# Splitting stage B of a token-mixing layer in two, and interleaving the first two tiles

## The chip, the cores and the metric

The kernel runs on the 8 cores of one Trainium2 chip. Every core runs the same program on its own part of the data; no core waits for another. The metric is the device time of the slowest core, in microseconds (us). The cores form two dies of four (0 to 3 and 4 to 7).

## What is computed

One layer of a streaming encoder on 4 prompt streams of 8192 positions and 32 sample streams of 64, 1024 channels wide. With h = rmsnorm(x), one projection `h @ w_in` of 4608 columns gives seven pieces: a, g_a, u, v, g_b (512 columns each) and r_a, r_b (1024 each). Then

```
pa  = (trailing-window mean of a, windows 2/4/8/16) - a;   pa = (pa @ w_pool per group) * pool_scale
y_a = (silu(g_a) * pa) @ w_a
vh  = layernorm(v);   z = W_s vh + b_s inside each chunk
y_b = (silu(g_b) * u * z) @ w_b
y   = rmsnorm(x + (sigmoid(r_a)*y_a + sigmoid(r_b)*y_b) @ w_o)
```

The outputs are y, the last 15 rows of a for every stream, and vh for the sample streams.

## The kernel before

Each core has 17 tiles of 256 positions: tiles 0 to 15 are half a prompt stream, tile 16 is four sample streams. All weights are cast to bf16 on their way into SBUF by DMAs that POOL issues at the start, in this order: `Win` in blocks of 512 columns (a, g_a, then w_pool, then v, g_b, u, r_a twice, r_b twice), `Wa`, `Wb`, `Wo`. They stay there.

A tile goes through three stages, each a run of matmuls on PE whose PSUM results ACT and DVE take up.

- **A** (`stage_A`): a and g_a, four column pairs ("pb" in the code: two 128-column blocks of 256 positions each, one PSUM bank); then the pooling sums on DVE (L369, L381).
- **B** (`stage_B`), in this order on PE: v (L572, two banks), g_b (2), u (2), r_a (4), the w_pool product ("Wp", L634, 2), the chunk product ("WT", L652, 2), r_b (4), `fa @ Wa` (4), `s_bf @ Wb` (4). ACT takes the sigmoids of r_a (L620) and r_b (L670); DVE takes u (L608), Wp into `fa` (L640, four operations, two for each bank), WT into `sga` and `s_bf` (L660, L664), the products of Wa and Wb (L677, L687) and their sum `mg`.
- **C** (`stage_C`): `mg @ Wo` (L716, 4 banks), residual (L720), final RMSNorm (L725 on ACT, L729 on DVE), store of y.

The loop issues B(t), A(t+1), C(t). Inside B(t), after u, stands the preparation of the next tile's input, `xprep_tile(t+1)`: squares on ACT (L294), a scale factor over DVE and POOL (L284, L286), the normalised bf16 tile `xn` on DVE (L297), and then its transposition into `hT`, for tile 1 on PE (L319, copied out by ACT in L323), from tile 2 on by DMA. The load of that tile is issued at the head of B(t) and goes into the x buffer that C(t-1) has just finished with (two x buffers), so it waits for the store of y(t-1).

**What sets the order.** `Sched.add` appends each operation to its engine's list; each engine runs its list strictly in program order. A dependency becomes a semaphore wait on the waiting engine. PSUM has 8 banks, handed out by `next_ps` in a fixed rotation: the k-th bank asked for is the one of request k-8, and the first matmul into it waits until every reader of that earlier use has finished. That wait stops PE, and with it all that stands behind it. At tile 0, between r_a and Wp, stands `setup_spatial`, the one-time preparation of the chunk matrices (four banks; PE L473 and L485, ACT L476, DVE L478 and L490).

Of the kernel before, what the change touches and what calls it, by code (L numbers as in the profile page):

```python
# [7 lines left out]
F32 = mybir.dt.float32  # L8
BF16 = mybir.dt.bfloat16
ALU = mybir.AluOpType  # L10
AF = mybir.ActivationFunctionType

P = 128
# [102 lines left out]
def build_program(NT):  # L116
# [33 lines left out]
    with ExitStack() as st:  # L150
        def sb(name, shape, dt):
            return st.enter_context(nc.sbuf_tensor(name, list(shape), dt))
# [18 lines left out]
        cols = sb("cols", [P, 16], F32)  # L171
        invc = sb("invc", [P, 4, H], F32)
        dA = sb("dA", [P, 4, H], F32)
        stats = sb("stats", [P, 512], F32)
        xb = [sb("xb%d" % i, [P, NSUB, D], F32) for i in range(2)]
        xn = [sb("xn%d" % i, [P, D], BF16) for i in range(2)]
        hT = [sb("hT%d" % i, [P, 8, T], BF16) for i in range(2)]
# [10 lines left out]
        n_buf = sb("n_buf", [P, NSUB, DP], BF16)  # L188
        sgb = sb("sgb", [P, 4, T], F32)
        s_bf = sb("s_bf", [P, 4, T], BF16)  # L190
        tmpc = sb("tmpc", [P, H], F32)
        cptb = sb("cptb", [64, 512], F32)

# [11 lines left out]
        bsr_p = mgf[:, 0:512].rearrange("p (g i) -> p g i", g=4)  # L205
        bsr_s = mgf[:, 512:1024].rearrange("p (g i) -> p g i", g=4)
        srb_flat = srb[:, :, :].rearrange("p a b -> p (a b)")
        stp = srb_flat[0:H, 0:512]
        sga_flat = sga[:, :, :].rearrange("p a b -> p (a b)")
        pA_flat = pA[:, :, :].rearrange("p a b -> p (a b)")  # L210
        pB_flat = pB[:, :, :].rearrange("p a b -> p (a b)")
# [10 lines left out]
        stat_ctr = [0]  # L222

        def stat(n=1):
            slot = stat_ctr[0] % 64
            stat_ctr[0] += 1
            return stats[:, slot * 8:slot * 8 + n], ("stat", slot)

# [9 lines left out]
        def dma(eng, out, in_, reads, writes, sem, name=""):  # L238
            if sem[0] in "cw":
                uniq[0] += 1  # L240
                sem = "%s_%d" % (sem, uniq[0])
            return S.add(eng, lambda e, o=out, i=in_: e.dma_start(out=o, in_=i), reads=reads, writes=writes,
                         dma=sem, name=name)
# [58 lines left out]
        def xprep_tile(ti):  # L302
            b = ti % 2
            for s in range(NSUB):
                xprep_sub(xb[b][:, s, :], ("xb", b, s), s)
# [28 lines left out]
        def proj_pb(col0, rhs_of_kc, nk, wkeys, lhs_of, rkeys):  # L334
            bank, bk = next_ps()

            def mm(e):
                ins = None
                for h in range(2):
                    for kc in range(nk):  # L340
                        ins = e.matmul(out=bank[:, h * T:(h + 1) * T], lhsT=lhs_of(kc, col0 + h * P),  # L341
                                       rhs=rhs_of_kc(kc), start=(kc == 0), stop=(kc == nk - 1))
                return ins
            S.add("pe", mm, list(wkeys) + list(rkeys), [bk])
            return bank, bk

        def win_pb(b, col0):
            return proj_pb(col0, lambda kc: hT[b][:, kc, :], 8, [("Win", col0 // 512)],
                           lambda kc, c: Win[:, kc, c:c + P], [("hT", b, 0), ("hT", b, 1)])

        def bank3(bank):
            return bank[:, :].rearrange("p (h t) -> p h t", h=2)
# [42 lines left out]
        def state_out(src_of_g, dst_rows, sem):  # L395
            bank, bk = next_ps()

            def tr(e):
                ins = None
                for g in range(4):  # L400
                    ins = e.transpose(out=bank[0:H, g * P:(g + 1) * P], in_=src_of_g(g), identity=identf[:, :])
                return ins
            S.add("pe", tr, ["a_buf", "identf"], [bk])
            S.add("act", lambda e: e.activation(out=stp, in_=bank[0:H, :], func=AF.Copy), [bk], [("srb", 0)])
            return dma("sp", dst_rows, srb_flat[1:H, 0:512], [("srb", 0)], [], sem, "state")

        out_ops = []

# [142 lines left out]
                dma("sp", lnb_row, lnb_d.partition_broadcast(P), [], ["pB"], "c")  # L551


        def stage_B(ti):
            kind, i = tiles[ti]
            sample = kind == "s"
            b = ti % 2
# [1 line left out]
            B2 = B2s if sample else B2p  # L559
            WT = WTs if sample else WTp  # L560

            if ti + 1 < NTT:
                load_x(ti + 1)

            ln_defer = []
# [44 lines left out]
                    op=ALU.mult), [bk, ("sgb", pb)], [("sgb", pb)])  # L610

            ln_finish()
            if ti + 1 < NTT:
                xprep_tile(ti + 1)
                if ti + 1 >= N_PE_TR:
                    transposes_tile(ti + 1)

            for pb in range(4):
                bank, bk = win_pb(b, C_RA + pb * 256)
                S.add("act", lambda e, pb=pb, bank=bank: e.activation(  # L620
                    out=sra[:, 2 * pb:2 * pb + 2, :], in_=bank3(bank), func=AF.Sigmoid),
                    [bk], [("sra", pb)])

            if ti == 0:
                setup_spatial()
# [1 line left out]
            for pb in range(2):  # L627
                bank, bk = next_ps()

                def mmp(e, pb=pb, bank=bank):  # L630
                    ins = None
                    for h in range(2):
                        g = 2 * pb + h
                        ins = e.matmul(out=bank[:, h * T:(h + 1) * T], lhsT=Wp[:, g, :], rhs=pa[:, g, :],  # L634
                                       start=True, stop=True)
                    return ins
                S.add("pe", mmp, ["Wp", ("pa", 2 * pb), ("pa", 2 * pb + 1)], [bk])
                for h in range(2):
                    g = 2 * pb + h
                    S.add("dve", lambda e, g=g, h=h, bank=bank: e.scalar_tensor_tensor(  # L640
                        out=fa[:, g, :], in0=bank[:, h * T:(h + 1) * T], scalar=psc_col(g), in1=sga[:, g, :],
                        op0=ALU.mult, op1=ALU.mult), [bk, ("cols", 8 + g), ("sga", pb)], [("fa", g)])

            for pb in range(2):
                bank, bk = next_ps()

                def mms(e, pb=pb, bank=bank):
                    ins = None
                    for h in range(2):
                        g = 2 * pb + h  # L650
                        for s in range(NSUB):
                            ins = e.matmul(out=bank[:, h * T + s * P:h * T + (s + 1) * P],  # L652
                                           lhsT=n_buf[:, s, g * P:(g + 1) * P], rhs=WT[:, g, :],
                                           start=True, stop=True)
                    return ins
                S.add("pe", mms, [("WT", tag), ("n", 0), ("n", 1)], [bk])
                for h in range(2):
                    g = 2 * pb + h
                    for s in range(NSUB):
                        S.add("dve", lambda e, g=g, h=h, s=s, bank=bank: e.scalar_tensor_tensor(  # L660
                            out=sga[:, g, s * P:(s + 1) * P], in0=bank[:, h * T + s * P:h * T + (s + 1) * P],
                            scalar=lng_col(g), in1=B2[:, g, :], op0=ALU.mult, op1=ALU.add),
                            [bk, ("cols", g), ("B2", tag)], [("sga", pb)])
                S.add("dve", lambda e, pb=pb: e.tensor_tensor(  # L664
                    out=s_bf[:, 2 * pb:2 * pb + 2, :], in0=sga[:, 2 * pb:2 * pb + 2, :],
                    in1=sgb[:, 2 * pb:2 * pb + 2, :], op=ALU.mult), [("sga", pb), ("sgb", pb)], [("s", pb)])

            for pb in range(4):
                bank, bk = win_pb(b, C_RB + pb * 256)
# [2 lines left out]
                    [bk], [("srb", pb)])  # L672

            for pb in range(4):
                bank, bk = proj_pb(pb * 256, lambda kc: fa[:, kc, :], 4, ["Wa"],
                                   lambda kc, c: Wa[:, kc, c:c + P], [("fa", g) for g in range(4)])
                S.add("dve", lambda e, pb=pb, bank=bank: e.tensor_tensor(  # L677
                    out=sra[:, 2 * pb:2 * pb + 2, :], in0=bank3(bank), in1=sra[:, 2 * pb:2 * pb + 2, :],
                    op=ALU.mult), [bk, ("sra", pb)], [("sra", pb)])

            if ti + 1 < NTT and ti + 1 < N_PE_TR:
                transposes_tile_pe(ti + 1)

            for pb in range(4):
                bank, bk = proj_pb(pb * 256, lambda kc: s_bf[:, kc, :], 4, ["Wb"],
                                   lambda kc, c: Wb[:, kc, c:c + P], [("s", 0), ("s", 1)])
                S.add("dve", lambda e, pb=pb, bank=bank: e.tensor_tensor(  # L687
                    out=srb[:, 2 * pb:2 * pb + 2, :], in0=bank3(bank), in1=srb[:, 2 * pb:2 * pb + 2, :],
                    op=ALU.mult), [bk, ("srb", pb)], [("srb", pb)])
                if pb >= 1:  # L690
                    q = pb - 1
                    S.add("dve", lambda e, q=q: e.tensor_tensor(
                        out=mg[:, 2 * q:2 * q + 2, :], in0=sra[:, 2 * q:2 * q + 2, :],
                        in1=srb[:, 2 * q:2 * q + 2, :], op=ALU.add), [("sra", q), ("srb", q)], [("mg", q)])
# [39 lines left out]


        stage_A(0)
        for ti in range(NTT):
            stage_B(ti)
            if ti + 1 < NTT:
                stage_A(ti + 1)  # L740
            stage_C(ti)
# [96 lines left out]
```

How the kernel before makes its waits and increments, by code:

```python
    def emit_engine(self, eng_name, eng):  # L99
        seen = {}
        for op in self.ops[eng_name]:
            for d in op.deps:
                sem, val = d.token
                if seen.get(id(sem), 0) >= val:
                    continue
                seen[id(sem)] = val
                eng.wait_ge(sem, val)
            ins = op.emit(eng)
            if op.token is not None:
                if op.is_dma:
                    ins.then_inc(op.token[0], 16)
                else:
                    ins.then_inc(op.token[0], 1)
```

## Time and profile before

| | |
|---|---|
| time, median of 2 runs | 894.78 us (894.38 to 895.17) |
| profiled execution, its own time | 893.52 us |
| span of its slowest core (core 2) | 892.0 us; the eight cores 881.0 to 892.0 us |
| busy on core 2 | PE 812.3 us (91%), DVE 526.5 us (59%), ACT 292.5 us (33%), POOL 68.2 us (8%) |
| granted TensorE clock, mean by core | 0.969 to 0.978 |

A row of the timeline gives the start in us from the span's start, the duration, the engine, the line, the operation with its tiles and the count of merged operations; in brackets, how long the engine stood idle before it and what released it. A matmul row's end is modelled and overlaps the next one's start by about 0.17 us, so starts are the better points to measure from. All times are of core 2 unless another core is named.

### The profile page before, as it was taken

What the parts mean: (1) busy time and instruction counts of PE and PEld (TensorE: products, weight loads), DVE (VectorE), ACT (ScalarE), POOL (GpSimd) and SP (SyncE); (2) the same over time, 40 slices, a digit from 0 to 9 for tenths busy, and PEclk for the clock granted to TensorE, in tenths of its full rate; (3) what the DMA queues carried; (4) which work ended last, traced back from release to release, by engine and by line L of the source; (5) the groups of instructions that cost most, each with busy time, mean ns of one, the idle gap of its engine ahead of it and who ended that gap; (6) DMA issues with size and microseconds to landing.
All of it is one profiled execution on the core that took longest, in us unless ns stands there. A gap on an engine that the chain in (4) does not pass through costs nothing.

```text
span 892.0 us, 18166 instructions; the slowest of 8 cores (881.0 to 892.0 us)
## 1 busy us (share of the span) xinstructions
PE 812.3 (91%) x6562; PEld 640.4 (72%) x6580; DVE 526.5 (59%) x1028; ACT 292.5 (33%) x460; POOL 68.2 (8%) x121
## 2 busy tenths in 40 slices
PE   0544899999999999999999999999999999899994
PEld 0423768787877878786868686868687878768682
DVE  2131466757575848475767666675657575747554
ACT  2112234242524243333333333424242425223431
POOL 6000001010101010000000000000010101000000
PEclk9867899999999999999999999999999999989998
DMA  9989914030302022212121121203040403021111
GB/s 155 174 134 166 157 32 119 1 119 1 113 7 102 18 95 25 95 25 96 25 81 39 53 67 48 73 27 94 1 119 1 117 4 102 18 92 30 33 69 47
DMA packets 58964, 61.90 MB, mean 69 GB/s; under 512 B 37223, under 2 KB 47079, under 8 KB 58878
## 3 DMA queue, kind: packets, MB, share of 16 engines
q1 hardware_dynamic: 46750, 46.95, 18.7%
q0 software_dynamic: 12128, 13.80, 10.7%
q8 instruction: 54, 0.88, 0.4%
q14 instruction: 32, 0.26, 0.1%
HBM read 48.17 MB, written 18.50 MB: 75 GB/s over the span
## 4 chain that ended last, share of the span: by engine, by line
PE 80%; DMA 9%; issue 3%; ACT 2%; DVE 2%; another core or an unknown queue 2%; POOL 1%; POOLq 0%; DVEq 0%; ACTq 0%; SPq 0%
PE ps L341 60%; PE ps L716 13%; DMA Win<-w_in 6%; PE ps L572 5%; DMA xb<-xp 2%; DMA yp<-xb 1%; POOL stats L286 1%; DVE xb L729 1%; PE ps L634 1%; ACT mg L725 1%; PE ps L652 1%; ACT xn L294 1%; ACT sra L620 0%; ACT L620 0%
## 5 line engine op out<-in xcount | busy, mean ns | idle before, releaser
L341 PE MATMUL ps<-hT,Win 128*128 128x256 bf16 x4352 | 493.4, 276 | 31.9 <-DMA Win<-w_in 26.3
L341 PEld LDWEIGHTS ps<-hT,Win 128*128 128x128 bf16 x4352 | 428.6, 99 | 92.1 <-issue 34.9
L716 PE MATMUL ps<-Wo,mg 128*128 128x512 bf16 x527 | 120.0, 387 | 4.4 <-DVE mg L695 3.2
L286 POOL TENSOR_TENSOR stats<-stats,cols 128x1 f32<-128x1 f32 (+1 forms) x103 | 56.4, 548 | 817.9 <-DVE stats L284 817.9
L716 PEld LDWEIGHTS ps<-Wo,mg 128*128 128x128 bf16 x544 | 54.0, 100 | 67.0 <-issue 8.6
L720 DVE TENSOR_TENSOR xb<-ps,xb 128x512 f32<-128x512 f32 x68 | 47.0, 691 | 49.5 <-PE ps L716 48.1
L725 ACT ACTIVATE mg<-xb 128x1024 bf16<-128x1024 f32 x34 | 35.9, 1057 | 114.4 <-PE ps L716 112.8
L572 PE MATMUL ps<-Win,hT 128*128 128x512 bf16 x271 | 63.7, 390 | 9.0 <-DMA Win<-w_in 9.0
L536 ACT ACTIVATE a_buf<-ps 128x512 f32<-128x512 f32 x34 | 20.3, 597 | 143.2 <-PE ps L341 143.2
L297 DVE SCALAR_TENSOR_TENSOR xn<-xb,stats,g_row 128x1024 bf16<-128x1024 f32 (+1 forms) x35 | 45.0, 1284 | 37.8 <-POOL stats L286 37.8
L670 ACT ACTIVATE srb<-ps 128x512 f32<-128x512 f32 x68 | 40.6, 597 | 75.7 <-PE ps L341 74.6
L341 PE MATMUL ps<-fa,Wa 128*128 128x256 bf16 x544 | 62.2, 273 | 0.0
L341 PE MATMUL ps<-s_bf,Wb 128*128 128x256 bf16 x544 | 62.2, 273 | 0.0
L284 DVE TENSOR_SCALAR stats<-stats 128x1 f32<-128x1 f32 (+1 forms) x103 | 15.6, 151 | 77.0 <-ACT xn L294 65.2
L729 DVE SCALAR_TENSOR_TENSOR xb<-xb,stats,fg_row 128x1024 f32<-128x1024 f32 x34 | 43.7, 1284 | 28.4 <-POOL stats L286 28.4
L572 PEld LDWEIGHTS ps<-Win,hT 128*128 128x128 bf16 x272 | 27.2, 100 | 42.6 <-issue 12.3
L341 PEld LDWEIGHTS ps<-fa,Wa 128*128 128x128 bf16 x544 | 53.2, 98 | 6.2
L341 PEld LDWEIGHTS ps<-s_bf,Wb 128*128 128x128 bf16 x544 | 53.3, 98 | 6.1
L294 ACT ACTIVATE xn<-xb 128x1024 bf16<-128x1024 f32 (+1 forms) x35 | 36.7, 1048 | 60.7 <-DMA xb<-xp 57.4
L677 DVE TENSOR_TENSOR sra<-ps,sra 128x512 f32<-128x512 f32 x68 | 47.0, 692 | 15.7 <-PE ps L341 15.6
L687 DVE TENSOR_TENSOR srb<-ps,srb 128x512 f32<-128x512 f32 x68 | 46.7, 687 | 7.1 <-PE ps L341 7.1
L660 DVE SCALAR_TENSOR_TENSOR sga<-ps,cols,B2p 128x128 f32<-128x128 f32 x128 | 44.6, 349 | 10.0
(78 smaller groups left out, 498.7 us busy)
## 6 DMA issues: line engine op xcount, KB each, us to landing
xb<-xp SPq DMA_DIRECT2D x16, 1024.0 KB, 5.1
yp<-xb SPq DMA_DIRECT2D x32, 512.0 KB, 2.8
Win<-w_in POOLq DMA_DIRECT2D x9, 1024.0 KB, 67.9
Wo<-w_o POOLq DMA_DIRECT2D x1, 2048.0 KB, 111.2
Wa<-w_a POOLq DMA_DIRECT2D x1, 1024.0 KB, 96.7
Wb<-w_b POOLq DMA_DIRECT2D x1, 1024.0 KB, 101.0
xb<-xs SPq DMA_DIRECT2D x1, 1024.0 KB, 5.5
ys<-xb SPq DMA_DIRECT2D x2, 512.0 KB, 2.7
```

The costliest lines, as they stand in the source:

```text
L286: S.add("pool", lambda e: e.tensor_tensor(out=rs[0:nparts, :], in0=tt[0:nparts, :], in1=neghalf[0:nparts, :], op=ALU.pow), [ktt, ("cols", ...
L294: S.add("act", lambda e: e.activation(out=xn[s_idx][0:nparts, :], in_=xsrc, func=AF.Square, accum_out=ss[0:nparts, :]), [kx], [kss, kxn])
L297: S.add("dve", lambda e: e.scalar_tensor_tensor(out=xn[s_idx][0:nparts, :], in0=xsrc, scalar=rs[0:nparts, :], in1=g_row[0:nparts, :], op0= ...
L341: ins = e.matmul(out=bank[:, h * T:(h + 1) * T], lhsT=lhs_of(kc, col0 + h * P), rhs=rhs_of_kc(kc), start=(kc == 0), stop=(kc == nk - 1))
L572: ins = e.matmul(out=bank[:, :], lhsT=hT[b][:, kc, s * P:(s + 1) * P], rhs=Win[:, kc, C_V:C_V + 512], start=(kc == 0), stop=(kc == 7))
L660: S.add("dve", lambda e, g=g, h=h, s=s, bank=bank: e.scalar_tensor_tensor(out=sga[:, g, s * P:(s + 1) * P], in0=bank[:, h * T + s * P:h * ...
L677: S.add("dve", lambda e, pb=pb, bank=bank: e.tensor_tensor(out=sra[:, 2 * pb:2 * pb + 2, :], in0=bank3(bank), in1=sra[:, 2 * pb:2 * pb + 2 ...
L687: S.add("dve", lambda e, pb=pb, bank=bank: e.tensor_tensor(out=srb[:, 2 * pb:2 * pb + 2, :], in0=bank3(bank), in1=srb[:, 2 * pb:2 * pb + 2 ...
L716: ins = e.matmul(out=bank[:, :], lhsT=mg[:, kc, s * P:(s + 1) * P], rhs=Wo[:, kc, h * 512:(h + 1) * 512], start=(kc == 0), stop=(kc == 7))
L720: S.add("dve", lambda e, s=s, h=h, bank=bank: e.tensor_tensor(out=xb[b][:, s, h * 512:(h + 1) * 512], in0=bank[:, :], in1=xb[b][:, s, h * ...
L725: S.add("act", lambda e, s=s, ss2=ss2: e.activation(out=mg[:, 4 * s:4 * s + 4, :].rearrange("p a b -> p (a b)"), in_=xb[b][:, s, :], func= ...
L729: S.add("dve", lambda e, s=s, rs2=rs2: e.scalar_tensor_tensor(out=xb[b][:, s, :], in0=xb[b][:, s, :], scalar=rs2, in1=fg_row[:, :], op0=AL ...
```

## The change

`stage_B` becomes `stage_B1` (v, g_b, u, next tile's preparation, one-time setup, Wp, WT) and `stage_B2` (r_a, r_b, Wa, Wb, `mg`). So in every tile r_a now comes behind Wp and WT instead of ahead of them. Tile 1 gets its own `fa2` and `sbf2`. The first tiles are issued as A(0), B1(0), transposes of tile 1 on PE, A(1), B1(1), B2(0), C(0), load of tile 2, B2(1) with the preparation of tile 2 inside it between Wa and Wb, A(2), C(1); from tile 2 on the loop issues B1(t), B2(t), A(t+1), C(t). The ring of small statistics slots is halved (32 for 64), and the 15-row state output is staged in `sra` instead of `srb`.

```diff
-        stats = sb("stats", [P, 512], F32)
+        stats = sb("stats", [P, 256], F32)
+        fa2 = sb("fa2", [P, 4, T], BF16)
+        sbf2 = sb("sbf2", [P, 4, T], BF16)
-        stp = srb_flat[0:H, 0:512]
+        stp = sra_flat[0:H, 0:512]
-            slot = stat_ctr[0] % 64
+            slot = stat_ctr[0] % 32
...
-        def stage_B(ti):
+        def stage_B1(ti, next_x=True):
+            fa_t, kfa = (fa2, 'fa2') if ti == 1 else (fa, 'fa')
+            sbf_t, ks = (sbf2, 's2') if ti == 1 else (s_bf, 's')
-            if ti + 1 < NTT:
+            if next_x and ti + 1 < NTT:
                 load_x(ti + 1)
...
             ln_finish()
-            if ti + 1 < NTT:
+            if next_x and ti + 1 < NTT:
                 xprep_tile(ti + 1)
                 if ti + 1 >= N_PE_TR:
                     transposes_tile(ti + 1)
-
-            for pb in range(4):
-                bank, bk = win_pb(b, C_RA + pb * 256)
-                S.add("act", lambda e, pb=pb, bank=bank: e.activation(
-                    out=sra[:, 2 * pb:2 * pb + 2, :], in_=bank3(bank), func=AF.Sigmoid),
-                    [bk], [("sra", pb)])
 
             if ti == 0:
                 setup_spatial()
...
+        def stage_B2(ti, pe_tr=True, mid_hook=None):
...
+            for pb in range(4):
+                bank, bk = win_pb(b, C_RA + pb * 256)
+                S.add("act", lambda e, pb=pb, bank=bank: e.activation(
+                    out=sra[:, 2 * pb:2 * pb + 2, :], in_=bank3(bank), func=AF.Sigmoid),
+                    [bk], [("sra", pb)])
 
             for pb in range(4):
                 bank, bk = win_pb(b, C_RB + pb * 256)
...
-            if ti + 1 < NTT and ti + 1 < N_PE_TR:
+            if pe_tr and ti + 1 < NTT and ti + 1 < N_PE_TR:
                 transposes_tile_pe(ti + 1)
 
+            if mid_hook is not None:
+                mid_hook()
+
             for pb in range(4):
...
         stage_A(0)
-        for ti in range(NTT):
-            stage_B(ti)
+        if NTT >= 3:
+            stage_B1(0)
+            if 1 < N_PE_TR:
+                transposes_tile_pe(1)
+            stage_A(1)
+            stage_B1(1, next_x=False)
+            stage_B2(0, pe_tr=False)
+            stage_C(0)
+            load_x(2)
+
+            def prep2():
+                xprep_tile(2)
+                if 2 >= N_PE_TR:
+                    transposes_tile(2)
+                else:
+                    transposes_tile_pe(2)
+            stage_B2(1, pe_tr=False, mid_hook=prep2)
+            stage_A(2)
+            stage_C(1)
+            first = 2
+        else:
+            first = 0
+        for ti in range(first, NTT):
+            stage_B1(ti)
+            stage_B2(ti)
             if ti + 1 < NTT:
                 stage_A(ti + 1)
             stage_C(ti)
```

## Rows read from the trace of the kernel before

**Rows 1.** The page: busy us, share of the span, instructions, by engine.
```profile
PE 812.3 (91%) x6562; PEld 640.4 (72%) x6580; DVE 526.5 (59%) x1028; ACT 292.5 (33%) x460; POOL 68.2 (8%) x121
```

**Rows 2.** Timeline of PE in the warm-up: u(0), setup, Wp, WT, r_b(0), C(0), A(2).
```profile
74.60 5.62 PE L341 MATMUL ps<-hT,Win 128*128 128x256 bf16 x32 [12.36 <-DMA Win<-w_in]
...
96.22 0.60 PE L473 MATMUL ps<-identf,srb 128*128 128x128 f32 x4
...
101.19 0.60 PE L634 MATMUL ps<-pa,Wp 128*128 128x256 bf16 x4
...
102.08 7.15 PE L341 MATMUL ps<-hT,Win 128*128 128x256 bf16 x64
...
124.28 6.85 PE L716 MATMUL ps<-Wo,mg 128*128 128x512 bf16 x31 [0.18 <-issue]
...
163.25 7.15 PE L341 MATMUL ps<-hT,Win 128*128 128x256 bf16 x64
```

**Rows 3.** Timeline of DVE and ACT in the warm-up: xprep(1), chunk setup, copy into hT.
```profile
81.00 0.14 DVE L284 TENSOR_SCALAR stats<-stats 128x1 f32<-128x1 f32 x1
...
84.10 1.28 DVE L297 SCALAR_TENSOR_TENSOR xn<-xb,stats,g_row 128x1024 bf16<-128x1024 f32 x1 [0.81 <-POOL stats L286]
...
99.09 1.72 DVE L490 SCALAR_TENSOR_TENSOR B2p<-ps,cols,mg 128x128 f32<-128x128 f32 x4 [0.99 <-PE ps L485]
...
113.26 1.94 ACT L323 ACTIVATE hT<-ps 128x1024 bf16<-128x1024 bf16 x2 [3.23 <-PE ps L319]
```

**Rows 4.** Timeline of tile 2 on PE: v; g_b with u and r_a; r_b.
```profile
177.14 3.62 PE L572 MATMUL ps<-Win,hT 128*128 128x512 bf16 x16
...
180.59 14.14 PE L341 MATMUL ps<-hT,Win 128*128 128x256 bf16 x128
...
195.45 7.15 PE L341 MATMUL ps<-hT,Win 128*128 128x256 bf16 x64
```

**Rows 5.** The same tile on ACT and DVE: squares of tile 3, its xn, fa, sga.
```profile
190.82 1.06 ACT L294 ACTIVATE xn<-xb 128x1024 bf16<-128x1024 f32 x1 [2.57 <-DMA xb<-xp]
...
195.63 1.28 DVE L297 SCALAR_TENSOR_TENSOR xn<-xb,stats,g_row 128x1024 bf16<-128x1024 f32 x1 [1.20 <-POOL stats L286]
196.83 1.66 DVE L640 SCALAR_TENSOR_TENSOR fa<-ps,cols,sga 128x256 bf16<-128x256 f32 x4
...
198.40 1.71 DVE L660 SCALAR_TENSOR_TENSOR sga<-ps,cols,B2p 128x128 f32<-128x128 f32 x4
```

**Rows 6.** Timeline of tile 15 (v on PE, fa on DVE), the last of the fourteen.
```profile
789.57 3.62 PE L572 MATMUL ps<-Win,hT 128*128 128x512 bf16 x16
...
809.77 1.65 DVE L640 SCALAR_TENSOR_TENSOR fa<-ps,cols,sga 128x256 bf16<-128x256 f32 x4
```

**Rows 7.** Waits of PE, whole span: total us, times, longest.
```profile
PE ps L341 <- ACT sra L620: 4.5, 6, 1.6
```

**Rows 8.** Timeline of tile 16: g_b, u and three of r_a; the held fourth; r_b.
```profile
841.90 12.39 PE L341 MATMUL ps<-hT,Win 128*128 128x256 bf16 x112
...
854.89 1.91 PE L341 MATMUL ps<-hT,Win 128*128 128x256 bf16 x16 [0.60 <-ACT pA L593]
...
857.52 7.15 PE L341 MATMUL ps<-hT,Win 128*128 128x256 bf16 x64
```

**Rows 9.** Timeline of PE on core 5: r_b of tile 6.
```profile
382.70 8.81 PE L341 MATMUL ps<-hT,Win 128*128 128x256 bf16 x64 [2.41 <-ACT sra L620]
```

**Rows 10.** The same on core 1.
```profile
376.98 7.15 PE L341 MATMUL ps<-hT,Win 128*128 128x256 bf16 x64 [1.92 <-ACT sra L620]
```

**Rows 11.** Timeline of core 2: C(16), released by the last mg.
```profile
874.90 8.08 PE L716 MATMUL ps<-Wo,mg 128*128 128x512 bf16 x31 [3.24 <-DVE mg L695]
```

**Rows 12.** Granted clock on core 5 around rows 9: window, busy by engine, PEclk, DMA.
```profile
385.00:391.00 6.00, 6.00 (x48) 5.02 (x46) 5.16 (x13) 1.80 (x3) 0.00 (x0) 0.83 0.52 73
```

**Rows 13.** DMA issues: count, KB each, median us from issue to landing.
```profile
hT<-xn SPq DMA_TRANSPOSE x30, 3.3
spp<-srb SPq DMA_DIRECT2D x1, 30.0 KB, 1.6
```

More of the change, by code:

```diff
@@ L207, in build_program @@
         srb_flat = srb[:, :, :].rearrange("p a b -> p (a b)")
-        stp = srb_flat[0:H, 0:512]
+        sra_flat = sra[:, :, :].rearrange("p a b -> p (a b)")
+        stp = sra_flat[0:H, 0:512]
         sga_flat = sga[:, :, :].rearrange("p a b -> p (a b)")
@@ L403, in state_out @@
             S.add("pe", tr, ["a_buf", "identf"], [bk])
-            S.add("act", lambda e: e.activation(out=stp, in_=bank[0:H, :], func=AF.Copy), [bk], [("srb", 0)])
-            return dma("sp", dst_rows, srb_flat[1:H, 0:512], [("srb", 0)], [], sem, "state")
+            S.add("act", lambda e: e.activation(out=stp, in_=bank[0:H, :], func=AF.Copy), [bk], [("sra", 0)])
+            return dma("sp", dst_rows, sra_flat[1:H, 0:512], [("sra", 0)], [], sem, "state")
         out_ops = []
@@ L640, in stage_B @@
                     S.add("dve", lambda e, g=g, h=h, bank=bank: e.scalar_tensor_tensor(
-                        out=fa[:, g, :], in0=bank[:, h * T:(h + 1) * T], scalar=psc_col(g), in1=sga[:, g, :],
-                        op0=ALU.mult, op1=ALU.mult), [bk, ("cols", 8 + g), ("sga", pb)], [("fa", g)])
+                        out=fa_t[:, g, :], in0=bank[:, h * T:(h + 1) * T], scalar=psc_col(g), in1=sga[:, g, :],
+                        op0=ALU.mult, op1=ALU.mult), [bk, ("cols", 8 + g), ("sga", pb)], [(kfa, g)])
             for pb in range(2):
@@ L664, in stage_B @@
                 S.add("dve", lambda e, pb=pb: e.tensor_tensor(
-                    out=s_bf[:, 2 * pb:2 * pb + 2, :], in0=sga[:, 2 * pb:2 * pb + 2, :],
-                    in1=sgb[:, 2 * pb:2 * pb + 2, :], op=ALU.mult), [("sga", pb), ("sgb", pb)], [("s", pb)])
+                    out=sbf_t[:, 2 * pb:2 * pb + 2, :], in0=sga[:, 2 * pb:2 * pb + 2, :],
+                    in1=sgb[:, 2 * pb:2 * pb + 2, :], op=ALU.mult), [("sga", pb), ("sgb", pb)], [(ks, pb)])
+        def stage_B2(ti, pe_tr=True, mid_hook=None):
+            kind, i = tiles[ti]
+            sample = kind == "s"
+            b = ti % 2
+            tag = "s" if sample else "p"
+            B2 = B2s if sample else B2p
+            WT = WTs if sample else WTp
+            fa_t, kfa = (fa2, 'fa2') if ti == 1 else (fa, 'fa')
+            sbf_t, ks = (sbf2, 's2') if ti == 1 else (s_bf, 's')
+            for pb in range(4):
[3 more added lines that the diff above has]
+                    [bk], [("sra", pb)])
             for pb in range(4):
@@ L674, in stage_B @@
             for pb in range(4):
-                bank, bk = proj_pb(pb * 256, lambda kc: fa[:, kc, :], 4, ["Wa"],
-                                   lambda kc, c: Wa[:, kc, c:c + P], [("fa", g) for g in range(4)])
+                bank, bk = proj_pb(pb * 256, lambda kc: fa_t[:, kc, :], 4, ["Wa"],
+                                   lambda kc, c: Wa[:, kc, c:c + P], [(kfa, g) for g in range(4)])
                 S.add("dve", lambda e, pb=pb, bank=bank: e.tensor_tensor(
@@ L679, in stage_B @@
                     op=ALU.mult), [bk, ("sra", pb)], [("sra", pb)])
-            if ti + 1 < NTT and ti + 1 < N_PE_TR:
+            if pe_tr and ti + 1 < NTT and ti + 1 < N_PE_TR:
                 transposes_tile_pe(ti + 1)
+            if mid_hook is not None:
+                mid_hook()
             for pb in range(4):
-                bank, bk = proj_pb(pb * 256, lambda kc: s_bf[:, kc, :], 4, ["Wb"],
-                                   lambda kc, c: Wb[:, kc, c:c + P], [("s", 0), ("s", 1)])
+                bank, bk = proj_pb(pb * 256, lambda kc: sbf_t[:, kc, :], 4, ["Wb"],
+                                   lambda kc, c: Wb[:, kc, c:c + P], [(ks, 0), (ks, 1)])
                 S.add("dve", lambda e, pb=pb, bank=bank: e.tensor_tensor(
```

## The prediction

> **What bounds the kernel now.** I read the page first: PE is busy 91% of the span, DVE 59% [rows 1]. Then the PE timeline, which has two regimes. In the warm-up PE waits for weights: u of tile 0 starts after 12.36 us of idling and ends at 80.22; r_b of tile 0 starts at 102.08 [rows 2]. From C(0) at 124.28 on, PE runs without holes. So I looked at one steady tile on PE [rows 4] and at what DVE and ACT do beside it [rows 5]; then at PE's waits [rows 7], which say what PE is nearest to waiting for. The reader should see two things: the holes that the change aims at lie between 80 and 102 us, and in steady state DVE is late behind the next tile's load without PE minding.
>
> **Why DVE is late.** Tile 2: v starts on PE at 177.14, which is when C(1) ends. C(1)'s result must be normalised, stored, and its buffer loaded again before the squares of tile 3 start at 190.82, released by the load; DVE makes xn until 196.91 and only then `fa` from 196.83, the first two (one bank of Wp) done by 196.83 + 1.66/2 = 197.66 [rows 4, 5]. That is 20.52 us after v's start, a time set by store and load and not by PE. r_b starts 195.45 - 177.14 = 18.31 us after v [rows 4]. So `fa` comes 2.2 us after r_b began, and nothing waits for it before Wa.
>
> **Steady tiles after the change.** PE's work per tile is the same; r_a only goes behind Wp and WT. What moves is the bank rotation. Counting requests from v: before, v 0-1, g_b 2-3, u 4-5, r_a 6-9, Wp 10-11, WT 12-13, r_b 14-17: r_b's first bank was r_a's, freed by ACT's sigmoid. After: Wp 6-7, WT 8-9, r_a 10-13, r_b 14-17: r_b's first bank is that of Wp, freed by the two `fa` operations. The rotation binds in the trace of before: PE's r_b was held six times by the sigmoid of r_a, 4.5 us [rows 7], and in tile 16 the fourth r_a, request 9, by the reader of v's second bank, request 1 [rows 8]. The new wait stops PE, with all of r_b, Wa, Wb and A(t+1) behind it. DVE's order doesn't change: xprep stays ahead of `fa`.
>
> The price per tile is (fa pair done - v start) + 0.1 for the semaphore - 18.31. Tile 2 gives 2.3, tile 15 (809.77 + 0.83 - 789.57 = 21.03) gives 2.8 [rows 5, 6]; the same reading in all fourteen tiles that prepare a successor (2 to 15) adds up to 39.6 us. The old wait for the sigmoid goes: r_b started 6.1 us beyond fourteen times 18.31, 4.5 of it idle by [rows 7]. **Net +33.5 us.** The later banks are free in time: WT's first, `sga` done at 198.40 + 1.71 = 200.1, is asked for 3.5 us after r_b's start [rows 5]. WT right behind u may wait some 0.2 us for the layer norm; that disappears in the larger wait after it.
>
> **The clock.** A wait of 2.4 us on PE can cost more than itself. On core 5 r_b after 2.41 us of idling took 8.81 us where 7.15 is normal, with the granted clock at 0.83 in that stretch: part of it ran at 1.2 instead of 2.4 GHz, +1.66 us [rows 9, 12]. On core 1 the same after 1.92 us took 7.15 [rows 10]. The new idle gaps (the stalls less the 0.17 us overlap) are 2.0 to 3.9 us, mostly on the far side of these two. Bounds for each tile: 0 and 1.66. I take 1.1, two in three paying, nearer to rows 9, which most gaps resemble: +15 us. The Trainium skill (TensorE: Matmul & The Clock Gate, section "A second HAM failure mode: psum-queue depth-cycling") says that frequent short idling of PE while it cycles through PSUM banks makes the clock oscillate, and the re-warming is paid between bursts. By that page every gap would pay, 14 x 1.66 = 23 us instead of 15; rows 9 agree, rows 10 do not.
>
> **Tile 16.** Its v is also normalised in fp32 for an output; the second of these holds v's second bank until just before 854.89 [rows 8]. Before, that met the fourth r_a. After, WT's second bank is that one, ahead of all of r_a. u ends at 841.90 + 0.17 + 7.0 = 849.1, the second WT runs at 854.89, r_a follows from 855.1, r_b from 862.1 instead of 857.5 [rows 8]: +4.5, and 1.66 for the clock after such a gap: **+6**.
>
> **The warm-up**, against A(2) at 163.25 [rows 2], step by step from u(0)'s end at 80.22:
> - setup on PE takes 101.19 - 96.22 = 5.0, as before, to 85.2 [rows 2]. WT waits for DVE's cast, which stands behind xprep(1), done at 85.4 [rows 3]: WT ends at 86.4. The second transpose of tile 1 needs a bank that DVE's B2p frees (1.72, to 87.6), its copy takes 1.0 [rows 3]: A(1) starts at 89.5.
> - A(1) 7.0, B1(1) 11.3: 107.8. r_a, r_b of tile 0: 121.8. Wa, Wb: 128.8. Before, r_b of tile 0 ran from 102.08 and C(0) from 124.28 without waiting for a weight [rows 2], so none is waited for now.
> - C(0) now stands directly behind Wb(0). The only such place before is C(16): 3.24 us for the last `mg`, and 8.08 for C instead of 6.85 [rows 11]. C(0) runs from 132.1 to 140.2. B2(1) from there: r_a, r_b, Wa to 157.7, Wb to 161.2.
> - Tile 2's preparation now waits in DVE's queue behind the Wa products, done 0.85 after Wa. xprep takes 81.00 to 85.38, 4.4 [rows 3], the DMA transposes 3.3 [rows 13]: hT(2) is there at 166.2, and DVE has Wb's products behind xprep. The load of tile 2, queued on SP behind both stores, lands about 13.5 us after C(0)'s end, at 153.7, in time (the same distance as 177.3 to 190.82 [rows 4, 5]).
> - A(2) starts at 166.2, 2.8 later than before, after 5 us of idling, so +1.66: **+4.5**. The filled holes are given back at C(0) and at A(2). Bounds: -7 if neither costs anything, +8.
>
> **Nothing**: `fa2`, `sbf2` (other addresses); 32 statistics slots (a tile uses 22, so a slot comes back 1.45 tiles later, its readers long done); the state copy in `sra`, read by a 1.6 us DMA [rows 13] some 20 us before the next r_a. Uncovered, each would add one such DMA. POOL sees the same small operations.
>
> **Sum.** Profiled execution 893.52 (span 892.0; 1.3 under the median of 894.78): 893.5 + 33.5 + 15 + 6 + 4.5 = 952.5; the slowest of eight cores draws the dearer gaps, +1.5: **954 us**, +6.6%.
>
> **Rivals.**
> - *The bank wait, with the clock untouched*, as in rows 10: 893.5 + 33.5 + 4.5 + 3 = 934. For it: one gap of 1.92 paid nothing. Against: most new gaps are longer.
> - *Every gap pays*, as in rows 9: 893.5 + 33.5 + 23 + 6 + 4.5 = 960.5, up to 970 where gaps near 4 us pay more. For it: rows 9 is the nearest row to most gaps. Against: it is one row, and the shortest gaps lie at rows 10. It is what the section of the Trainium skill named above would make of this kernel.
> - *The bank wait bites in only some tiles*, because the store and load get shorter once the cores drift apart: half of 33.5, little clock: about 917.
> - *Not slower: no bank wait.* If the first `fa` pair is done before PE comes to r_b, the steady state is as before and only the warm-up counts: 893.5 - 7 = 886.5 to 893.5 + 10 (warm-up's and tile 16's costs) = 904. The point that decides is 18.3 us after v's start; all fourteen readings are at 20.2 to 22.3, so it would need a mistake of mine about the rotation, against which rows 7 and 8 speak. Even its best is under 1% faster.
>
> **Chances.** Forecast (some gaps pay) 0.54; clock untouched 0.17; every gap 0.16; some tiles only 0.05; no bank wait 0.08. The range 930 to 970 takes in the first three, their bounds and the warm-up's, and leaves out about 0.18. About 2% (18 us) is what a measurement of this kernel can tell from no change; only the last case and part of the one before lie within it: slower by over 2% 0.89, within 0.10, faster 0.01.
>
> **What would show it.** In the trace of after: PE's r_b matmuls waiting for DVE L640's successor in every tile from 2 on, 2 to 4 us each, some 38 us in all, and no more wait for the sigmoid; some r_b groups of 64 at 8 to 9 us; one 5 us gap in tile 16 ahead of r_a; gaps ahead of C(0) and A(2), with A(2) within 5 us of 163. If PE waits for nothing in the steady tiles, the bank count is wrong; if the waits are there and r_b keeps 7.15, the clock term is.

## The result and the profile after

The changed kernel takes 950.29 us (median of 11 runs) beside 895.44 for the kernel before (10 runs on the same chip), with a ratio of 1.0553, 95% interval 1.0501 to 1.0605. Forecast were 954 us, 930 to 970, and slower. Four of the eleven runs, and the profiled one, are disturbed (a die at a lower granted clock than the other, or a time over 1.5% above the fastest), so the ratio leaves them out (the median of the other seven is 944.59 us), and what follows is read on core 7, the slowest core of the undisturbed die (span 941.6 us; the same core had 889.2 before).

The page of the slowest core, as in [rows 1]:

```profile
span 960.4 us, 18182 instructions; the slowest of 8 cores (924.6 to 960.4 us)
PE 831.0 (87%) x6580; PEld 645.7 (67%) x6580; DVE 526.1 (55%) x1028; ACT 290.9 (30%) x458; POOL 68.2 (7%) x121
```

DVE and ACT do as much work as before; PE's share fell. PE's waits on core 7 (total us, times, longest), the answer to [rows 7]:

```profile
PE ps L344 <- DVE fa L640: 25.4, 14, 3.4
...
PE ps L652 <- ACT n_buf L595: 6.8, 11, 0.9
PE ps L344 <- DMA hT<-xn: 5.8, 1, 5.8
PE ps L737 <- DVE mg L716: 5.7, 2, 2.9
PE ps L488 <- ACT srb L479: 5.0, 2, 4.0
PE ps L652 <- ACT pA L599: 4.6, 1, 4.6
...
PE ps L652 <- DVE sgb L614: 2.3, 4, 0.6
```

The first line is the forecast wait, in fourteen tiles; the wait on the sigmoid is gone. Tile 2 of core 7, in order of time, the answer to [rows 4, 5]:

```profile
183.30 3.62 PE L578 MATMUL ps<-Win,hT 128*128 128x512 bf16 x16
...
193.74 0.60 PE L634 MATMUL ps<-pa,Wp 128*128 128x256 bf16 x4
...
194.79 0.61 PE L652 MATMUL ps<-WTp,n_buf 128*128 128x128 bf16 x8 [0.45 <-ACT n_buf L595]
195.23 7.15 PE L344 MATMUL ps<-hT,Win 128*128 128x256 bf16 x64
197.33 1.06 ACT L297 ACTIVATE xn<-xb 128x1024 bf16<-128x1024 f32 x1 [2.79 <-DMA xb<-xp]
...
201.80 1.28 DVE L300 SCALAR_TENSOR_TENSOR xn<-xb,stats,g_row 128x1024 bf16<-128x1024 f32 x1 [0.86 <-POOL stats L289]
...
203.00 1.66 DVE L640 SCALAR_TENSOR_TENSOR fa<-ps,cols,sga 128x256 bf16<-128x256 f32 x4
204.02 7.15 PE L344 MATMUL ps<-hT,Win 128*128 128x256 bf16 x64 [1.64 <-DVE fa L640]
```

r_a runs from 195.23; the load lands at 197.3, xn follows, `fa` starts at 203.00, and r_b starts when its first two operations are done, 20.7 us after v. Before it was 18.3. WT, too, now waits, 0.45 us for the layer norm.

Where the time went on core 7, by the starts of v in tiles 2 and 16 and the span's end (46.18 us is a tile without any wait, the shortest of before; what the fourteen take beyond it is called their excess below):

| stretch | before | after | difference |
|---|---|---|---|
| start to v of tile 2 | 176.85 | 183.30 | +6.5 |
| fourteen tiles, beyond 14 x 46.18 | 13.7 | 51.9 | +38.2 |
| v of tile 16 to the end | 52.1 | 59.9 | +7.8 |
| span | 889.2 | 941.6 | +52.4 |

The line of the fourteen tiles is made of the waits on `fa` (25.4), of WT (6.8 + 1.7; the fourth wait on `sgb` is tile 16's) and 6.0 of half clock (what r_b took beyond its 7.15 us), less 3.9 of sigmoid waits and 1.7 of half clock that went: 34.3. The other 4 us are the 0.17 us by which modelled ends overlap starts, at two dozen more waits.

### The profile page after: what moved, and what is told of

Same layout as the page of the kernel before. It is cut to its first block, busy times and chain, and to the rows that moved or that the text cites. A ratio compares the mean times of both kernels' runs of the same rounds, so it can differ in the third digit from the quotient of the medians.

```text
span 960.4 us, 18182 instructions; the slowest of 8 cores (924.6 to 960.4 us)
## 1 busy us (share of the span) xinstructions
PE 831.0 (87%) x6580; PEld 645.7 (67%) x6580; DVE 526.1 (55%) x1028; ACT 290.9 (30%) x458; POOL 68.2 (7%) x121
## 4 chain that ended last, share of the span: by engine, by line
PE 57%; DMA 13%; issue 11%; DVE 7%; POOL 4%; ACT 3%; SPq 3%; DVEq 0%; POOLq 0%; ACTq 0%
PE ps L344 42%; PE ps L737 13%; DMA xb<-xp 8%; POOL stats L289 4%; DMA yp<-xb 3%; SPq L245 3%; DMA srb<-w_s 2%; ACT mg L746 2%; DVE xb L750 2%; DVE fa L640 1%; DVE stats L287 1%; DVE stats L585 1%; PE ps L578 1%; ACT xn L297 1%; PE ps L652 1%
## 5 line engine op out<-in xcount | busy, mean ns | idle before, releaser
L344 PE MATMUL ps<-hT,Win 128*128 128x256 bf16 x4352 | 510.3, 280 | 62.4 <-DVE fa L640 35.2
L344 PEld LDWEIGHTS ps<-hT,Win 128*128 128x128 bf16 x4352 | 435.7, 101 | 131.8 <-issue 67.3
L737 PE MATMUL ps<-Wo,mg 128*128 128x512 bf16 x544 | 122.7, 384 | 5.7 <-DVE mg L716 5.7
L344 PE MATMUL ps<-s_bf,Wb 128*128 128x256 bf16 x512 | 58.5, 273 | 0.0
L578 PEld LDWEIGHTS ps<-Win,hT 128*128 128x128 bf16 x272 | 27.0, 100 | 45.9 <-issue 15.6
L344 PEld LDWEIGHTS ps<-s_bf,Wb 128*128 128x128 bf16 x512 | 50.1, 98 | 5.8
L660 DVE SCALAR_TENSOR_TENSOR sga<-ps,cols,B2p 128x128 f32<-128x128 f32 x128 | 44.6, 348 | 10.0
```

Of the source, the lines that this page charges most:

```text
L578: ins = e.matmul(out=bank[:, :], lhsT=hT[b][:, kc, s * P:(s + 1) * P], rhs=Win[:, kc, C_V:C_V + 512], start=(kc == 0), stop=(kc == 7))
L737: ins = e.matmul(out=bank[:, :], lhsT=mg[:, kc, s * P:(s + 1) * P], rhs=Wo[:, kc, h * 512:(h + 1) * 512], start=(kc == 0), stop=(kc == 7))
```

## The experiments

Theory A: r_b waits for Wp's bank, that for `fa`, that for the preparation, that for the load, that for the store. Theory B: the interleaved start costs the time. Theory C: DVE is late whatever PE asks for, and the wait only moves. All ratios are to the kernel before on the same chip.

**e1: the order alone.** The two first tiles one after the other again.

```diff
-        if NTT >= 3:
+        if NTT >= 99:
```

> Only the new order inside a tile (r_a behind Wp and WT) is kept; the first two tiles are issued one after the other as before. Theory A (r_b's first PSUM bank is now freed by DVE's fa, late behind the next tile's preparation): the loss stays, since all of it but the 4.5 us of the warm-up sits in tiles 2 to 16; tile 1 gains a 15th such wait of about 2 us. Time 950 - 4.5 + 2 = 945 to 950 us, PE waiting on fa 15 times. Theory B (the interleaved start costs the time, by late loads or a shifted store and load pattern): about 895 us.

Measured: 943.03 us, ratio 1.0516 (1.0457 to 1.0575). PE's wait on its slowest core:

```profile
PE ps L344 <- DVE fa L640: 30.2, 15, 3.6
```

Fifteen waits, and nearly all of the loss (2 us less than the 945 to 950 expected). Theory B falls as the main cause; what the start does cost is e2's to show.

**e2: the interleaving alone.** From tile 2 on r_a stands ahead of Wp and WT.

```diff
+            if ti >= 2:
+                ...   # r_a and its sigmoid, ahead of Wp
...
-            for pb in range(4):
-                bank, bk = win_pb(b, C_RA + pb * 256)
+            if not (ti >= 2):
+                for pb in range(4):
+                    bank, bk = win_pb(b, C_RA + pb * 256)
```

> Only the interleaved start is kept; from tile 2 on r_a stands ahead of Wp and WT again. Theory A: steady tiles as before, the start costs what its steps gave, +4.5 us: 895 + 4.5 = 900 us (895 to 905), A(2) starting 2 to 6 us later than before on the slowest core, no wait of r_b on fa. Theory B: 945 to 950 us.

Measured: 904.29 us, 1.0096 (1.0056 to 1.0135); no wait on `fa` on any core. The start costs 1%, at the upper edge of what was expected. On its slowest core:

```profile
PE ps L488 <- ACT srb L479: 6.7, 2, 5.7
...
PE ps L344 <- ACT sra L627: 4.7, 3, 2.1
```

The second line is the sigmoid wait of before. The first has grown from 1.8 in all and 0.9 at most: the one-time setup waits for ACT (e10).

**e3: the bank alone.**

```diff
+            if ti >= 2:
+                ps_ctr[0] -= 4
             for pb in range(4):
                 bank, bk = win_pb(b, C_RB + pb * 256)
```

> The new order everywhere; the one edit is that r_b from tile 2 on takes the four banks that r_a has just used instead of the next four of the rotation, so its first matmul waits for the sigmoid of r_a and not for fa. Theory A: no PE wait on fa in r_b; the sigmoid waits of before (some 6 us) return, and tile 16 keeps its wait of 5 us at WT: 895 + 4.5 + 6 = 905 us (900 to 912). Theory C (DVE's lateness itself is what PE pays, whichever bank is asked for): the wait moves to Wa or to a later bank and the time stays near 950 us.

Measured: 912.14 us, 1.0186 (1.0134 to 1.0239). A tile on its slowest core:

```profile
241.63 0.61 PE L652 MATMUL ps<-WTp,n_buf 128*128 128x128 bf16 x8 [0.57 <-ACT n_buf L595]
242.07 14.14 PE L344 MATMUL ps<-hT,Win 128*128 128x256 bf16 x128
```

r_a and r_b are one unbroken run of 128 matmuls, with order and DVE as in the changed kernel: the bank is the cause. The edit also moves the banks of all later requests by four; e4, which leaves the banks alone and moves their reader, takes the same wait away. What is left in a tile is WT's wait (0.57, some 0.7 us of the tile), which I had not carried into the 905; of the sigmoid waits that I had carried into it, 6 us, only 0 to 2.2 by core came back.

**e4: the preparation behind s_bf.**

```diff
-            if next_x and ti + 1 < NTT:
+            if not (ti >= 2) and next_x and ti + 1 < NTT:
                 xprep_tile(ti + 1)
...
+            if (ti >= 2) and next_x and ti + 1 < NTT:   # behind s_bf
+                xprep_tile(ti + 1)
```

> The new order and the new banks; from tile 2 on the preparation of the next tile's input is queued behind fa, sga and s_bf instead of ahead of them. Theory A: the bank of Wp is free long before r_b, so the wait on fa goes, and so does the old wait on the sigmoid: 895 + 4.5 (start) + 6 (tile 16) - 6 = 899 us (893 to 906). The transposes of the next tile are then due about 6 us ahead of its stage A. Theory C: the transposes come late and A(t+1) waits instead, 920 us or more.

Measured: 914.39 us, 1.0177 (1.0105 to 1.0248), 8 us above the expected range. The wait on `fa` and that on the sigmoid are both gone:

```profile
293.19 0.60 PE L634 MATMUL ps<-pa,Wp 128*128 128x256 bf16 x4
...
294.35 0.61 PE L652 MATMUL ps<-WTp,n_buf 128*128 128x128 bf16 x8 [0.56 <-ACT n_buf L595]
294.39 1.65 DVE L640 SCALAR_TENSOR_TENSOR fa<-ps,cols,sga 128x256 bf16<-128x256 f32 x4
294.79 14.14 PE L344 MATMUL ps<-hT,Win 128*128 128x256 bf16 x128
```

`fa` now starts 1.2 us after Wp does, and its first pair is done 12.65 us after v (mean of the fourteen tiles on all cores) instead of 21.0. The excess of the fourteen tiles is 16.6 to 18.3 us on all cores (before: 10.7 to 15.6), WT's wait again (8.5 us of idling on every core). The rest of the miss is the start: on this execution's slowest core the setup waited 7.2 us for ACT.

**e5: y stored from sra**, so that the load no longer waits for the store.

```diff
-                    out=xb[b][:, s, :], in0=xb[b][:, s, :], scalar=rs2, in1=fg_row[:, :],
+                    out=ysb, in0=xb[b][:, s, :], scalar=rs2, in1=fg_row[:, :],   # ysb: half of sra
```

> The changed kernel with its order and its banks as they are; the one edit is that stage C writes the normalised y into sra (idle at that time) and stores it from there, so the next load into the x buffer no longer waits for the store, 2.8 us. Theory A (r_b waits for fa, fa for the preparation, that for the load, that for the store): fa is done some 2.5 us earlier against PE, 17.7 to 19.8 us after v's start instead of 20.2 to 22.3; the wait on fa falls from 30 to 35 us to under 10 and with it most of the half-clock stretches: 905 to 920 us. Theory C (DVE is late by its own work, not by store and load): the wait on fa stays near 30 us, 943 us or more.

Measured: 924.9 us, 1.0312 (1.0257 to 1.0366). Tile 3 on core 2:

```profile
232.03 3.62 PE L578 MATMUL ps<-Win,hT 128*128 128x512 bf16 x16
...
238.63 0.39 SPq L245 DMA_DIRECT2D xb<-xp  x1
...
244.22 1.06 ACT L297 ACTIVATE xn<-xb 128x1024 bf16<-128x1024 f32 x1 [0.83 <-DMA xb<-xp]
...
250.19 1.65 DVE L640 SCALAR_TENSOR_TENSOR fa<-ps,cols,sga 128x256 bf16<-128x256 f32 x4
```

The load is issued 6.6 us after v instead of 8.9 (192.19 - 183.30 in tile 2 above), but now runs beside the store and takes 5.6 us instead of 5.1; `fa`'s first pair is done 19.0 us after v instead of 20.5. In the mean of all cores and steady tiles the load takes 6.2 us, in the kernel before 5.2, and the pair is done at 19.5 instead of 21.0. The wait on `fa` falls from 22 to 35 us to 3.5 to 10.7 by core. Store and load are links of the chain. The time is 5 us above what I expected: the gain in the chain is 1.5 and not 2.5, and WT's wait, 9.2 to 9.4 us on every core, has no term in the expectation.

**e6: the kernel before, preparation behind s_bf**: the edit of e4 in the old order.

> The kernel before, with one move: the preparation of the next tile's input is queued behind s_bf instead of ahead of r_a, on ACT, DVE and SP. Theory A: the sigmoids of r_a no longer stand behind the load, so the six or more waits of r_b on them (4 to 8 us per core) go and nothing else moves: 895 - 6 = 889 us (885 to 893). Theory C: the preparation is then too late for the next A, or the sigmoids of r_b stand behind it, and the time is 895 us or more.

Measured: 896.29 us, 0.9986 (0.9954 to 1.0018): nothing, where I expected 6 us. On its slowest core:

```profile
PE ps L341 <- DMA hT<-xn: 3.2, 5, 1.6
...
PE ps L341 <- DVE srb L688: 2.1, 4, 1.2
...
PE ps L341 <- ACT sra L616: 0.9, 1, 0.9
```

The sigmoid wait went, and A waits for the transposes and for Wb's banks instead. Here theory C holds: the preparation came too late.

**e7: the small parts** (32 slots, state rows in `sra`) in the kernel before.

> The kernel before with only the two small parts of the change: 32 statistics slots for 64 and the state output staged in sra. Theory A: no difference, 895 us (892 to 898). If slot reuse made engines wait, every tile would pay and the time would be above 900 us.

Measured: 898.65 us, 1.0019 (0.9986 to 1.0052). Nothing, as said (0.7 above the range, on a chip where the kernel before took 898.2).

**e8: what the theory would build.**

```diff
+        load_x(1)                       # right behind load_x(0)
...
-            stage_B1(1, next_x=False)
+            stage_B1(1, next_x=False, part='a')   # v, g_b
             stage_B2(0, pe_tr=False)
+            stage_B1(1, next_x=False, part='b')   # u, Wp, WT
```

with the old order and e6's place for the preparation from tile 2 on, e5's store, and tile 2 prepared between r_a(1) and r_b(1). The history rows of x, which stood in tile 1's buffer until then, go to `sra`.

> What the theory would build: from tile 2 on the old order with the late preparation of e6; y stored from sra; at the start the interleaving, with x of tile 1 loaded right behind tile 0, u, Wp and WT of tile 1 moved between Wb(0) and C(0) to cover the wait for mg, and tile 2 prepared between r_a(1) and r_b(1). Theory A: the steady gain of e6 (6 us) and an A(2) about 6 us earlier than before instead of 5 to 9 us later: 895 - 12 = 883 us (879 to 890). If the start cannot be filled because the weights themselves arrive too late, 889 us as e6.

Measured: 891.16 us, 0.9917 (0.988 to 0.9953), 1 us above the expected range. The start is filled: v of tile 2 starts at 164.0 to 176.0 us by core, before at 171.3 to 177.1. The steady gain failed as in e6 (4.4 us of waits for the transposes on the slowest core).

**e9: e8 with the preparation between Wp and WT**, and the prompt state rows transposed behind u of tile 15.

```diff
+            if (ti >= 2) and next_x and ti + 1 < NTT:   # behind fa, ahead of WT
+                xprep_tile(ti + 1)
...
+            if (not sample) and i == NT - 1:            # moved from A to B1, behind u
+                out_ops.append(state_out(lambda g: a_buf[:, g, T:T + H], spp_d[:, :], "st"))
```

> e8 with two more moves: the preparation of the next tile stands between Wp and WT (behind fa, ahead of sga) instead of behind s_bf, and the prompt state rows are transposed behind u of tile 15 instead of ahead of C(14). Theory A: the waits of A on the DMA transposes (4.4 us in e8) and the wait on the pooling ahead of the state rows (3.1 us and the half clock after it) go, nothing else moves: e8 less 6 us, a ratio of 0.985 to the kernel before (0.980 to 0.990). If DVE's preparation ahead of sga holds Wb or Wa instead, the ratio stays at 0.992 or above.

Measured: 881.75 us, 0.9823 (0.9785 to 0.9862): within the expected ratio, and 1.8% below the kernel before. The excess of the fourteen tiles is 7.1 to 7.2 us on every core; no wait for the transposes is left, and none on the pooling ahead of the state rows. The two moves were not run apart.

**e10: the changed kernel with x of tile 1 loaded early** (`load_x(1)` behind `load_x(0)`, the history rows in `sra` as in e8; one run).

> The changed kernel; the one edit is that x of tile 1 is loaded right behind x of tile 0, ahead of the small tables. Theory A (what held the first setup matmul on some cores, 7.2 and 10.4 us in e4 and e5, is ACT's squares of tile 1 waiting for that load, ahead of the setup's copy in ACT's order): that wait is 0.8 to 1.0 us on every core, as in the kernel before, and tile 2's v starts at most 183 us into the span; the waits on fa stay at 14, 20 to 35 us. If the setup is held by its own inputs, the wait stays on several cores.

Measured: 952.02 us. On each core no setup wait is longer than 1.1 us; core 7, the slowest:

```profile
PE ps L345 <- DVE fa L641: 32.5, 14, 3.9
...
PE ps L489 <- ACT srb L480: 1.8, 2, 0.9
```

v of tile 2 starts at 173.5 to 181.0 us, in the changed kernel at 174.5 to 189.1; the waits on `fa` are 23.1 to 32.5, and with them the time stays. So the setup was held by ACT's squares of tile 1, waiting for x ahead of the setup's copy.

**e11: the changed kernel with the old order in tile 16 alone** (e2's edit with `sample` as condition; one run).

> The changed kernel; the one edit is that tile 16 alone takes r_a ahead of Wp and WT again. Theory A: the wait of WT for the second fp32 copy (4.6 us) goes, only 0.4 to 1.3 us is left at the last r_a; from v of tile 16 to the last matmul's end 43 to 45 us on every core instead of 49 to 51. The waits on fa in tiles 2 to 15 stay.

Measured: 955.01 us. v of tile 16 to the end of the last matmul takes 44.6 to 45.1 us on every core, in the changed kernel 49.5 to 51.0; what is left at the second fp32 copy, core 7:

```profile
PE ps L344 <- ACT pA L599: 0.7, 1, 0.7
```

## Why the prediction was right, and where it was off

**The bank count** was right: fourteen waits on `fa` here, none in e2, e3 and e4, and e3 removes them by the bank alone. So was what makes `fa` late: its first pair is done 21.0 us after v in the mean of all tiles and cores, before the change and after it, and e4 and e5 move it from the side of the preparation and of the store. The waits were forecast at +33.5 us net; on core 7 the fourteen tiles grew by 38.2, of which 4.3 are clock (6.0 less 1.7): 33.9. Not all of it stands where I said: the wait on `fa` is 25.4 and not "some 38 us in all", and WT, for which I had 0.2 us a tile, idles 8.5 in the fourteen. (Two slips that change nothing: the readings of `fa` on core 2 begin at 20.4 and not at 20.2, and an A(2) at 166.2 is 2.95 later and not 2.8.)

**The clock** was mis-sized for most cores: forecast +15, measured 4.3 on core 7. The granted clock in such an r_b of core 7, and the r_b itself, 8.81 us for its 64 matmuls instead of 7.15 (columns as in [rows 12]):

```profile
850.00:858.70 8.70, 8.70 (x66) 7.15 (x66) 4.56 (x12) 1.79 (x3) 0.00 (x0) 0.80 0.20 38
...
849.92 8.81 PE L344 MATMUL ps<-hT,Win 128*128 128x256 bf16 x64 [2.18 <-DVE fa L640]
```

Over all 392 waits on `fa` in tiles 2 to 15 of cores 4 to 7 of the changed kernel and of all cores of e1, e10 and e11, whose steady tiles are the same:

| idle gap ahead of r_b, us | waits | r_b slowed | mean loss, us |
|---|---|---|---|
| under 1.9 | 259 | 0 | 0.0 |
| 1.9 to 2.2 | 47 | 22 | 0.8 |
| 2.2 to 2.5 | 28 | 17 | 1.0 |
| 2.5 to 3.0 | 26 | 21 | 1.3 |
| 3.0 and more | 32 | 29 | 1.7 |

From 1.9 us on, the mean loss is 1.15 us, and I had taken 1.1. The step that failed is the length of the gaps, which I put at 2.0 to 3.9 us: two in three are under 1.9. I let WT's wait go as one that "disappears in the larger wait after it". In the sum it does, but it cuts PE's idling in two, 0.5 us ahead of WT and 1.6 ahead of r_b in the tile shown, and most such gaps cost no clock. That the two in one piece would have cost it is argued from the table; no run took WT's wait away and left the one on `fa`. The rival that every gap pays falls, 89 of 392. With it goes the reading of the Trainium skill (TensorE: Matmul & The Clock Gate, "A second HAM failure mode: psum-queue depth-cycling") that I set beside it: PE did idle in every tile over a PSUM bank, and the clock followed only in the longer gaps. The rival without clock loss falls as well.

Core 7 is a mild case, though. In e10 and e11 half clock in the fourteen tiles is 2.8 to 14.8 us by core, 7.7 in the mean, against 1.8 in the kernel before; on the slowest core of each, which sets the time, it is 14.8 and 14.2, so 13.0 and 12.4 more than before beside the 15 forecast. The gaps are longer there as well (32.5 and 31.0 us of waits on `fa`); why some cores draw longer ones is open.

**Tile 16**: forecast +6, on core 7 +7.8. The rows there, as in [rows 8, 11]:

```profile
898.33 0.59 PE L652 MATMUL ps<-WTs,n_buf 128*128 128x128 bf16 x4 [4.64 <-ACT pA L599]
898.71 15.43 PE L344 MATMUL ps<-hT,Win 128*128 128x256 bf16 x128
...
923.99 8.75 PE L737 MATMUL ps<-Wo,mg 128*128 128x512 bf16 x32 [2.87 <-DVE mg L716]
```

The wait and the clock behind it (15.43 for 14.14) are as forecast. C(16) ran 1.7 us slower here than on this core before, after the same gap (8.75 beside 7.07). This need not come from the change: before it, five of the eight cores took 8.1 to 8.8 us for C(16), after it core 7 alone, and in the mean of the eight cores the stretch from v of tile 16 grew by 6.2 (53.0 to 59.2).

**The warm-up**: forecast were A(2) 2.8 us later and 1.66 of clock in it, so +4.5 up to v of tile 2. On core 7 A(2) starts 5.1 later (168.04 beside 162.95), and v 6.5.

```profile
70.17 6.15 PE L344 MATMUL ps<-hT,Win 128*128 128x256 bf16 x32 [6.88 <-DMA Win<-w_in]
...
77.99 1.06 ACT L297 ACTIVATE xn<-xb 128x1024 bf16<-128x1024 f32 x1 [12.67 <-DMA xb<-xp]
...
80.08 0.57 ACT L479 ACTIVATE srb<-ps 128x512 f32<-128x512 f32 x1
...
80.80 1.13 PE L488 MATMUL ps<-srb,ones 128*128 128x128 f32 x8 [4.05 <-ACT srb L479]
...
90.20 7.15 PE L344 MATMUL ps<-hT,Win 128*128 128x256 bf16 x64 [1.33 <-ACT hT L326]
...
132.50 8.75 PE L737 MATMUL ps<-Wo,mg 128*128 128x512 bf16 x32 [2.87 <-DVE mg L716]
...
168.04 8.52 PE L344 MATMUL ps<-hT,Win 128*128 128x256 bf16 x64 [5.83 <-DMA hT<-xn]
```

The gaps ahead of C(0) and A(2) are those forecast, each with half clock behind it. One step failed: "setup on PE takes 101.19 - 96.22 = 5.0, as before". In the kernel before the squares of tile 1 are done long ahead of the setup, which stands behind r_a; here the setup's copy (80.08) stands right behind them in ACT's list, and they wait for x (77.99). The setup waited up to 9.2 us for it (core 6). With it the mean start of v in tile 2 over the eight cores is 183.7 us against 174.3, and 179.2 to 180.4 in e2 to e5, which begin in the same way. e10 shows the cause: with x loaded early the mean is 178.0, +3.7.

So the mechanism was right, and the total near in part by luck. On core 7 the terms come to 33.9 + 4.3 + 7.8 + 6.5 = 52.5, where the sum had 59.0: less clock, and against it a dearer start and a slow C(16). The median of the seven runs that the ratio goes by is 9 us below 954. The rival "not slower" and that of "some tiles only" fall; the small parts cost nothing (e7).

## What to carry to other kernels

Reordering matmuls on PE also reorders who frees whose PSUM bank: for each stage, count back along the rotation to the stage whose bank it takes over, and look up when the last reader of that bank is done, even if nothing waited for this reader until now. A reader that is late but harmless is a wait held in reserve; move its own cause (here the preparation, behind `fa` and ahead of WT) before moving the matmuls. And where an early stage is filled with later work, look at what else stands in line on the helper engines: here one late load held the setup through ACT's queue.

## What the runs showed of the hardware

Whether a wait of PE cost its clock as well went with its length: of 392 waits on `fa` the 259 under 1.9 us cost none, and of the 32 of 3 us and more 29 did, with up to 2.9 us lost. The length alone does not decide it: after the same 2.87 us C(16) on core 7 took 7.07 us before the change and 8.75 after it. And a load that runs beside a store of the same core took 6.2 us in the mean of e5, and 5.2 in the kernel before (104 loads each): issued 2.3 us earlier after v, it landed 1.4 earlier.
